# Where the token blocks lie in SBUF: five byte offsets against one

### Which function is being tuned?

```python
proj = x @ w_in                                   # and nine slices of it
x = layer_norm(ALPHA * x + y, ln_g[l, 0], ln_b[l, 0])
...
g, u = jnp.split(x @ w_in, 2, axis=-1)            # swiglu, D_FF = 5632
return (jax.nn.silu(g) * u) @ w_out
```

### What does the change do?

All sixteen blocks begin 112 bytes past the weights' base, high ones, and 112 + 256 bytes past it, low ones. Before, blocks 0 to 3 lay at 0, 16, 32 and 48, and blocks 4 to 15 at 64. Both buffers grow by 48 bytes (64 as allocated). The four columns of `expo` move behind the other constants, so that all that follows, from `at_pool` on, stays where it was.

```diff
-SKEW = [(0, 16, 32, 48, 64)] * 6
+SKEW = [(112,)] * 6
...
-        xhi = sb("xhi", [P, KT * S + SHIFT // 4], F32R)
+        xhi = sb("xhi", [P, KT * S + 112 // 4], F32R)
         at_xlo = at_xhi + 4 * KT * S + APART
         place[0] = at_xlo
-        xlo = sb("xlo", [P, KT * S + SHIFT // 4], F32R)
+        xlo = sb("xlo", [P, KT * S + 112 // 4], F32R)
...
-        expo = sb("expo", [P, 4])
         small = sb("small", [P, 128])
...
         mod = sb("mod", [P, ADA])
+        expo = sb("expo", [P, 4])
```

### What does the profiler show before the change?

How to read it: one execution, slowest core, us unless ns; L and a number is a source line. 1 busy time by engine, 2 the same in 40 slices (tenths; PEclk the granted TensorE clock), 3 DMA queues, 4 the chain that set the end, 5 groups by cost and what they waited for, 6 DMA issues and landing times.

```text
span 2652.1 us, 46200 instructions
## 1 busy us (share of the span) xinstructions
PE 2547.8 (96%) x18094; PEld 2376.9 (90%) x18094; DVE 1646.6 (62%) x1911; ACT 1254.3 (47%) x1513; POOL 86.8 (3%) x141
## 2 busy tenths in 40 slices
PE   8999999999889999999999979999799999999997
PEld 7979999999779999999988868978799999997885
DVE  3555466456758777777777764544656666665555
ACT  3454465454454444444444454434555555554443
POOL 0000000000101000000000010000000000000000
PEclk9999999999999999999999989999999999999998
DMA  7445534567647888888877725425345555555552
GB/s 276 177 157 194 191 139 155 193 222 287 251 159 267 323 342 322 348 320 347 345 291 292 275 103 190 159 96 183 135 176 190 191 193 191 192 191 186 195 195 95
DMA packets 79993, 579.04 MB, mean 218 GB/s; under 512 B 8880, under 2 KB 9008, under 8 KB 9776
## 3 DMA queue, kind: packets, MB, share of 16 engines
q1 hardware_dynamic: 64208, 465.60, 47.6%
q0 software_dynamic: 14000, 101.46, 9.9%
q10 hardware_dynamic: 1712, 10.95, 1.1%
HBM read 575.87 MB, written 2.10 MB: 218 GB/s over the span
## 4 chain that ended last, share of the span: by engine, by line
PE 95%; DVE 2%; issue 1%; POOL 1%; ACT 1%; DMA 0%; DVEq 0%; ACTq 0%; POOLq 0%
PE ps L1475 59%; PE ps L1514 25%; PE ps L1479 7%; POOL small L419 1%; PE ps L1440 1%; PE ps L1712 0%; DVE res L1136 0%; DVE xlo L903 0%; DVE xn L1165 0%; PE ps L1575 0%; PE ps L1746 0%; PE ps L1778 0%; PE ps L1757 0%; PE ps L1608 0%; PE ps L1620 0%
## 5 line engine op out<-in xcount | busy, mean ns | idle before, releaser
L885 DVE TENSOR_TENSOR wlo<-raw,whi 128x1024 fp32r<-128x1024 f32 x876 | 1057.7, 1223 | 795.7 <-ACT whi L496 792.1
L496 ACT ACTIVATE whi<-raw 128x1024 fp32r<-128x1024 f32 x876 | 917.6, 1060 | 1038.0 <-PE ps L1475 612.2
L1475 PE MATMUL ps<-xhi,whi 128*128 128x256 f32 x4240 | 1183.5, 279 | 17.5 <-DVE wlo L885 7.7
L1475 PE MATMUL ps<-xlo,whi 128*128 128x256 f32 x4240 | 1179.2, 278 | 0.0
L1475 PE MATMUL ps<-xhi,wlo 128*128 128x256 f32 x4240 | 1178.6, 278 | 0.0
L1475 PEld LDWEIGHTS ps<-xhi,whi 128*128 128x128 f32 x4240 | 799.8, 189 | 19.2 <-issue 11.6
L1475 PEld LDWEIGHTS ps<-xlo,whi 128*128 128x128 f32 x4240 | 800.1, 189 | 0.4
L1475 PEld LDWEIGHTS ps<-xhi,wlo 128*128 128x128 f32 x4240 | 799.9, 189 | 0.0
L1514 PE MATMUL ps<-whi,dhi 128*128 128x512 f32 x704 | 218.2, 391 | 4.1 <-DVE conv L1386 4.1
L911 DVE SCALAR_TENSOR_TENSOR ada<-ada,cb 128x2048 f32<-128x2048 f32 x96 | 219.5, 2286 | 0.0
L1514 PE MATMUL ps<-wlo,dhi 128*128 128x512 f32 x704 | 217.7, 390 | 0.0
(11 more groups left out here) (256 smaller groups left out, 1767.2 us busy)
## 6 DMA issues: line engine op xcount, KB each, us to landing
raw<-in_stream SPq DMA_DIRECT2D x438, 1024.0 KB, 4.8
ada<-in_w_ada POOLq DMA_DIRECT2D x96, 1024.0 KB, 6.6
gamma<-in_ln_g ACTq DMA_DIRECT2D x3, 1024.0 KB, 8.0
beta<-in_ln_b ACTq DMA_DIRECT2D x3, 1024.0 KB, 12.6
mem_nat<-in_mem SPq DMA_DIRECT2D x2, 1024.0 KB, 7.7
res<-in_x SPq DMA_DIRECT2D x1, 2048.0 KB, 21.4
res<-in_x ACTq DMA_DIRECT2D x1, 2048.0 KB, 10.2
out<-xn SPq DMA_DIRECT2D x4, 512.0 KB, 2.7
```

Source lines behind the costliest of these rows:

```text
L496: act.activation(whi[:, h % 4], raw[g % 4][:, 1024 * half:1024 * half + 1024], ACT.Copy)\
L885: dve.tensor_tensor(wlo[:, h % 4], raw[g % 4][:, 1024 * half:1024 * half + 1024], whi[:, h % 4].bitcast(F32), ALU.subtract).then_inc(lo_re ...
L1475: ins = pe.matmul(o, w[:, k, P * m:P * m + P], a(kt), start=begins and n == 0 and m % 2 == 0, stop=ends and n == 2, skip_group_check=True)
```

### How long did it take before?

| | |
|---|---|
| median of 3 runs | 2656.58 us (2650.78 to 2656.96) |
| the profiled execution | 2653.68 us |
| its span | 2652.1 us |
| PE busy | 2547.8 us, 96% of the span |
| DVE busy | 1646.6 us, 62% |
| ACT busy | 1254.3 us, 47% |
| PE's share of the chain that ended last | 95% |

### What was expected?

TensorE was taken to bound the kernel, with the form "T" product 59% of the chain that ended last; 2656.6 less 16.5 us for the entry blocks gave 2640 us, range 2615 to 2695.

### What happened to the run time?

Run time stayed within half a per cent, down by 0.45%.

| | before | after |
|---|---|---|
| median of 6 runs each | 2655.48 us | 2642.57 us |
| lowest to highest | 2650.78 to 2656.96 | 2641.25 to 2644.80 |
| ratio after to before, 95% interval | | 0.9955 (0.9945 to 0.9965) |
| span of the profiled execution | 2652.1 us | 2639.6 us |
| PE busy | 2547.8 us | 2537.2 us |

What follows compares the result with a forecast made beforehand.

Steps and rivals of the forecast that it cites:

- one term: Entry blocks at 0 to 48 bytes, token products: 48 x 5.2 ns = 0.25 us a chunk, 16.5 us over 66 chunks.
- The step that failed: Token products: 64 bytes lies clear of the weights' own reads, likeliest 112 too, so every block goes at 113.3 ns.
- a rival, 64 good only by way of the entry blocks: Token products: that, or 112 as bad as 16 to 48; twelve blocks lose 43 us, 2697 us; chance of slower 0.35.
- The reading under it: Attention's outputs, at 64 bytes without entry blocks, never go faster than 10.60 us for 90 matmuls, 117.8 ns.
- The products that have the token blocks as their stationary operand: Form "N" line, 7% of the chain, with the blocks as stationary operand: expected unchanged.
- The idle time ahead of the products: Larger allocations, copies into the blocks and moved constants were said to cost nothing that ends a wait.

### Why was the prediction right, and where it was not?

The main cause of the measured outcome: the first four token blocks of each chunk lay at 0 to 48 bytes, where the product runs at 116 to 120 ns a matmul, and at 112 bytes they run at 113.3. With the four entry blocks put back and the other twelve left at 112 bytes, the kernel took 2656.8 us, against 2642.6 without them and 2655.8 before. That the place is slow, and not the steps of 16 bytes from block to block, is shown for 48 bytes alone: with all sixteen blocks there the kernel took 2702.6 us.

- The forecast of 2640 us rested on one term: 0.25 us for the first four blocks (the entry blocks) in each of 66 chunks of 192 matmuls, 16.5 us. Its direction, its place and its size held: these blocks cost 15.9 us above 113.3 ns a matmul, and 15.1 of them went, the little left being the starts after a wait or after other matmuls.
- The step that failed: that a block at 64 bytes is fast by its place, clear of the weights' own reads, and that 112 would be like it. With all sixteen blocks at 64 bytes and no entry blocks the kernel took 2687.1 us, at 117.8 ns nearly throughout. At 64 bytes the product keeps either of two paces, and the entry blocks, slow themselves, were what brought it to 113.3 wherever the run from them into the later blocks was unbroken. At 112 it comes back to 113.3 within one to three blocks of a disturbance (a wait, other matmuls, or blocks elsewhere); at 64 it did not change within an unbroken run. The forecast is close because 112 happens to have what was wrongly taken as a property of 64; no block at 112 had been seen, so that part was luck.
- The prediction had a rival, 64 good only by way of the entry blocks, at 2697 us, just outside its own range to 2695. As a statement on 64 the rival was right, and 64 alone measured 2687.1 us; it did not hold for 112. The reading under it was wrong: the attention's outputs, also at 64 bytes, were said never to go faster than 117.8 ns, but that was the first of their eight groups of 96 matmuls. In the same trace the other seven ran at 113.3, 90 matmuls in 10.21 us, which would have shown both paces at 64 beforehand.
- Nothing was set down for matmuls outside the diff. The attention's outputs lie at 64 bytes, and their pace depends on the blocks that ran before them. Following or alternating with token blocks at 64 that had been led to 113.3, seven of their eight groups ran at 113.3; with token blocks at 112, which run at 113.3 too, all eight run at 117.8, 3.0 us more. So it is not the pace itself that is handed on from one offset to another. Moved to 112 as well, they run at 113.3 behind their first few matmuls.
- Nor was it counted that some chunks before had stayed at 117.8 in their later blocks: 3.3 us more gain. The two nearly cancel. In the profiled execution a stretch at half clock, 2.8 us, takes most of the rest; whether it belongs to the change is not shown.
- The products that have the token blocks as their stationary operand, forecast unchanged, took 176.8 us from start to start, before 176.5. The idle time ahead of the products stayed within a microsecond, as forecast.

### What carries over to other kernels?

Where matmuls run back to back and nothing is waited for, read the distance between starts by operand block, not the mean of the line: 5 ns a matmul on a quarter of the token matmuls was 0.6% of this kernel. A pace seen at one address may depend on what ran before, so look whether the same address shows another pace elsewhere in the trace, above all after idle time, before taking it as the address's own. A place that comes back to the fast pace by itself is worth more than one that has to be led there, and the products that follow a changed one are to be checked too.

### What did the runs show of the hardware?

The fp32r product with 256 moving columns has a pace that depends on where the moving block lies, the weights' addresses being fixed: 118.3 ns throughout at 48 bytes, 117.8 or 113.3 at 64, 113.3 at 112 but for the first one to three blocks after a disturbance. The two paces at 64 belong to the same instructions at the same addresses; either one is kept through hundreds of unbroken matmuls, and the faster one from one pair of buffers at 64 to another and back. It is not carried over from another offset (behind blocks at 112 running at 113.3, the outputs at 64 ran at 117.8), and after a few other matmuls and 1.6 us of idle time the other pace can hold (117.8 ahead, 113.3 behind, with all blocks at 64). Only the moving operands were shifted, so whether their place relative to the weights counts, or their place as such, is open, and so is what holds the pace.

The Trainium skill, SBUF — State Buffer, section A bandwidth-pool intuition that's wrong (but worth ruling out), lists for TensorE a second, independent read port for the weight load. No run here shows whether the two reads meet; what the runs show is that the moving operand's place alone changes the time by 60 us, 2642.6 at 112 bytes to 2702.6 at 48.

Around the same 2.95 us of idle time the granted clock fell to 1.2 GHz in the profiled executions of the changed kernel, of that with all blocks at 64 bytes and of that with the outputs at 112 too; it stayed at 2.4 GHz in those of the kernel before, of that with the entry blocks put back and of that with all blocks at 48.
